# Expert frames gathered as quarter rows and turned by VectorE in 32x32 squares

### What does this kernel compute?

```python
def grouped_moe(h, router_w, router_b, w1, w3, w2):
    ...                      # scores, best group, top 2 experts in it, gates
    order = jnp.argsort(flat_e)
    ...                      # each expert's frames are padded to whole blocks
    h_pad = jnp.concatenate([hf, jnp.zeros((1, D), h.dtype)], axis=0)[tok_pad].reshape(nb, MOE_BLOCK, D)

    def expert_block(args):
        hb, e = args
        return (jax.nn.silu(hb @ w1[e]) * (hb @ w3[e])) @ w2[e]

    y_pad = lax.map(expert_block, (h_pad, block_expert)).reshape(rows, D) * gate_pad[:, None]
    out = jnp.zeros((n + 1, D), h.dtype).at[tok_pad].add(y_pad)[:n]
```

### What was edited?

Each frame's row of `h` is seen as four quarters of 256 values. Four indexed transfers per block replace the one: transfer r brings, to partition 32q+j, quarter q of the frame in row 32r+j of the block (1 KB each, 512 pieces per block). One VectorE transpose, which turns each 32x32 square on its own, then writes `xT` from it. TensorE's eight transposes, their two PSUM banks and the two copies out of them are gone. GpSimd waits for the VectorE transpose before it gathers into that buffer again. In `mix` the index table has four columns per block: the last TensorE step of the numbering makes two 128x128 products instead of two 128x64 ones, two VectorE operations instead of one cast write the indices, and three small VectorE operations and an iota are prepared earlier.

```diff
-def gather_frames(eng, io, keep, s, index):
-
-    eng.indirect_dma_start(out=keep["e_x"][:, s, :], out_offset=None, in_=io["h"][:, :],
-                           in_offset=bass.IndirectOffsetOnAxis(ap=index, axis=0),
-                           bounds_check=ROWS - 1, oob_is_err=False).then_inc(keep["e_x_loaded"][s], 16)
+def gather_pieces(eng, io, keep, s, index):
+
+    for r in range(QUARTERS):
+        eng.indirect_dma_start(out=keep["e_x"][:, s, r, :], out_offset=None,
+                               in_=io["h"].rearrange("t (q c) -> (t q) c", q=QUARTERS),
+                               in_offset=bass.IndirectOffsetOnAxis(ap=index[:, r:r + 1], axis=0),
+                               bounds_check=ROWS * QUARTERS - 1, oob_is_err=False).then_inc(keep["e_x_loaded"][s], 16)
...
 mix, SyncE:
-            sp.wait_ge(keep["e_x_loaded"][0], 16)
+            sp.wait_ge(keep["e_x_loaded"][0], 64)
             first_row(0, 0, "w3")
             second_row(0, "w3")
...
 mix, TensorE:
-            eng.matmul(frames_back[0:HALF_ROWS, 0:BLOCKS], stack[:, :], sums[:, 0:BLOCKS], start=True, stop=True)
-            eng.matmul(frames_back[HALF_ROWS:P, 0:BLOCKS], stack[:, :], sums[:, BLOCKS:HALF_BLOCKS], start=True, stop=True)\
-               .then_inc(frames_summed, 1)
+            for r in (0, 1):
+                mm = eng.matmul(frames_back[:, r * HALF_BLOCKS:(r + 1) * HALF_BLOCKS],
+                                stack[:, r, :, :].rearrange("p q j -> p (q j)"), sums[:, :], start=True, stop=True)
+            mm.then_inc(frames_summed, 1)
...
 mix, VectorE:
-            eng.tensor_copy(keep["frame_of"][:, :], frames_back[:, 0:BLOCKS]).then_inc(frames_known, 1)
+            for lane in (0, 1):
+                back = frames_back[:, 0:2 * HALF_BLOCKS].rearrange("p (r n) -> p n r", r=2)[:, lane * BLOCKS:(lane + 1) * BLOCKS, :]
+                eng.scalar_tensor_tensor(out=keep["piece_of"][:, :, 2 * lane:2 * lane + 2], in0=back, scalar=float(QUARTERS),
+                                         in1=quarter[:, :].unsqueeze(2).broadcast_to([P, BLOCKS, 2]),
+                                         op0=ALU.mult, op1=ALU.add).then_inc(frames_known, 1)
...
 experts, GpSimd:
-                    eng.wait_ge(*xpe.after("xT1", 2 * j + s))
+                    eng.wait_ge(*xdve.after("xT", 2 * j + s))
                     hold(eng, held)
...
-                    gather_frames(eng, io, keep, s, idx[:, s:s + 1])
+                    gather_pieces(eng, io, keep, s, idx[:, s, :])
...
 experts, TensorE:
-            def turn_x(b, s, j):
-                eng.wait_ge(x_loaded[s], 16 * (j + 1))
-                for half in (0, 1):
-                    eng.wait_ge(*(xdve.after("xT1", b - 1) if half else xact.after("xT0", b - 1)))
-                    for k in range(4):
-                        mm = eng.transpose(XT[half][:, k * P:(k + 1) * P], x[:, s, 4 * half + k:D:KD], ident)
-                    mm.then_inc(*xpe.done(f"xT{half}"))
...
-                if following:
-                    turn_x(b + 1, 1 - s, j + s)
                 if not first:
                     second(b - 1, *before(s, j), place_of(b - 1))
...
 experts, ScalarE:
-            def copy_x(b, s):
-                eng.wait_ge(*xpe.after("xT0", b))
-                eng.wait_ge(*pe.after("h3", b - 2))
-                eng.copy(xT[:, s, 0:4, :], XT[0][:, :].rearrange("p (k t) -> p k t", k=4)).then_inc(*xact.done("xT0"))
...
 experts, VectorE:
-            def copy_x(b, s):
-                eng.wait_ge(*xpe.after("xT1", b))
+            def turn_x(b, s, j):
+                eng.wait_ge(x_loaded[s], 64 * (j + 1))
                 eng.wait_ge(*pe.after("h3", b - 2))
-                eng.tensor_copy(xT[:, s, 4:8, :], XT[1][:, :].rearrange("p (k t) -> p k t", k=4))\
-                   .then_inc(*xdve.done("xT1"))
+                eng.transpose(xT[:, s, :, :].rearrange("p k (r t) -> p r k t", r=QUARTERS),
+                              x[:, s, :, :].rearrange("p r (i k) -> p r k i", k=KD)).then_inc(*xdve.done("xT"))
...
             def body(b, s, j, first=False, following=True):
+                if following:
+                    turn_x(b + 1, 1 - s, j + s)
                 if not first:
                     turned(b - 1)
                 eng.wait_ge(*act.after("a", b))
                 eng.wait_ge(*pe.after("h3", b))
                 eng.tensor_tensor(g[:, :], a[:, :], H3[:, :], ALU.mult).then_inc(*dve.done("g"))
-                if following:
-                    copy_x(b + 1, 1 - s)
```

More of the change, by code:

```diff
@@ L37 @@
 BLOCKS = HALF_BLOCKS // 2
+QUARTERS = 4
+QUARTER = P // QUARTERS
+PIECE = D // QUARTERS
 ALPHA = 2.0 ** 0.25
@@ L108, in constants @@
     sb("row", [P, TILES, 2], I32)
-    sb("frame_of", [P, BLOCKS], I32)
     info = sb("block_info", [1, 3, HALF_BLOCKS], I32)
@@ L2356, in mix @@
         col_i, col, clear = sb("d_col_i", [P, 2], I32), sb("d_col", [P, 2]), sb("d_clear", [P, 2])
-        stack = sb("d_stack", [P, HALF_ROWS])
+        at_i, quarter_i, quarter = sb("d_at_i", [P, 1], I32), sb("d_quarter_i", [P, 1], I32), sb("d_quarter", [P, 1])
+        stack = sb("d_stack", [P, 2, QUARTERS, QUARTER])
         rank_i, part_i = sb("d_rank_i", [P, N2], I32), sb("d_part_i", [P, 2, N2], I32)
@@ L2367, in mix @@
         in_row = sb("d_in_row", [P, N2, HALF_ROWS])
-        sums = sb("d_sums", [P, HALF_BLOCKS])
+        sums = f[:, 0:HALF_BLOCKS]
         info_row, frames, frames_back = FT, HT[0], HT[1]
@@ L2448, in _ @@
             eng.wait_ge(numbered, 6)
+            eng.iota(at_i[:, :], pattern=[[0, 1]], base=0, channel_multiplier=1).then_inc(numbered, 1)
+            eng.wait_ge(numbered, 7)
             eng.memset(frame[NEW:2 * NEW, 2 * NT:N2], 0.0).then_inc(numbered, 1)
-            eng.wait_ge(numbered, 7)
+            eng.wait_ge(numbered, 8)
             eng.memset(frame[DH:P, 2 * NT:N2], 0.0).then_inc(numbered, 1)
-            eng.wait_ge(numbered, 8)
+            eng.wait_ge(numbered, 9)
             eng.wait_ge(*dve.after("z1", NT - 2))
@@ L2459, in _ @@
             eng.wait_ge(stored[1], 16 * (NT // 2 + 1))
-            eng.wait_ge(frames_known, 1)
-            gather_frames(eng, io, keep, 0, keep["frame_of"][:, 0:1])
+            eng.wait_ge(frames_known, 2)
+            gather_pieces(eng, io, keep, 0, keep["piece_of"][:, 0, :])
         @block.tensor
@@ L2646, in prepare @@
                 eng.wait_ge(padded, 1)
-                eng.wait_ge(numbered, 8)
-                at(eng.tensor_tensor(stack[:, :], keep["ident"][:, 0:HALF_ROWS], keep["ident"][:, HALF_ROWS:P], ALU.add))
+                eng.wait_ge(numbered, 9)
+                halves = [keep["ident"][:, o:o + HALF_ROWS].rearrange("p (r j) -> p r j", r=2).unsqueeze(2)
+                          .broadcast_to([P, 2, QUARTERS, QUARTER]) for o in (0, HALF_ROWS)]
+                at(eng.tensor_tensor(stack[:, :, :, :], halves[0], halves[1], ALU.add))
+                at(eng.tensor_scalar(quarter_i[:, :], at_i[:, :], 5, None, ALU.arith_shift_right))
+                at(eng.tensor_copy(quarter[:, :], quarter_i[:, :]))
                 at(eng.memset(clear[:, 0:1], 0.0))
@@ L2828, in experts @@
         KE = DE // P
-        XT = [ctx.enter_context(nc.psum_tensor(f"e_XT{b}", [P, 512], F32)) for b in range(2)]
         H1 = ctx.enter_context(nc.psum_tensor("e_H1", [P, 512], F32))
@@ L2838, in experts @@
         upper, lower = slice(0, HALF_ROWS), slice(HALF_ROWS, P)
-        idx = sb("e_idx", [P, 2], I32)
+        idx = sb("e_idx", [P, 2, QUARTERS], I32)
         x = keep["e_x"]
@@ L2851, in experts @@
         held, sp_held = sem("e_pool_held"), keep["e_sp_held"]
[L2853 to L2856, removed]
+        xdve = Steps(sem("e_x_dve_steps"), ["xT"], ahead=2)
+        pe = Steps(sem("e_pe_steps"), ["h1", "h3"], ahead=2)
         act = Steps(sem("e_act_steps"), ["a"])
@@ L2920, in _ @@
             pool.begin(eng)
-            gather_frames(eng, io, keep, 1, keep["frame_of"][:, 1:2])
+            gather_pieces(eng, io, keep, 1, keep["piece_of"][:, 1, :])
             with eng.Fori(0, PAIRED - 1) as j:
                 for s in (0, 1):
-                    eng.wait_ge(*xpe.after("xT1", 2 * j + s))
+                    eng.wait_ge(*xdve.after("xT", 2 * j + s))
                     hold(eng, held)
-                    eng.tensor_copy(idx[:, s:s + 1], keep["frame_of"][:, bass.ds(2 * j + s + 2, 1)])\
+                    eng.tensor_copy(idx[:, s:s + 1, :], keep["piece_of"][:, bass.ds(2 * j + s + 2, 1), :])\
                        .then_inc(*pool.done("idx"))
@@ L2931, in _ @@
                     hold(eng, held)
-                    gather_frames(eng, io, keep, s, idx[:, s:s + 1])
+                    gather_pieces(eng, io, keep, s, idx[:, s, :])
         @block.tensor
         def _(eng):
-            xpe.begin(eng)
             pe.begin(eng)
@@ L2984, in body @@
                 place = place_of(b)
-                eng.wait_ge(*xact.after("xT0", b))
-                eng.wait_ge(*xdve.after("xT1", b))
```

(19 more changed lines are left out.)

### What did one profiled run look like?

One profiled execution on the slowest core, in us unless ns is written; L12 is line 12 of the kernel. 1 busy time (PEld: TensorE's weight loads), 2 busy tenths in 40 slices (PEclk: granted clock), 3 DMA queues, 4 the chain that ended last, 5 costly groups with the idle time before them and its releaser, 6 DMA issues. The chain is left out here.

```text
span 3700.9 us, 76830 instructions
## 1 busy us (share of the span) xinstructions
PE 3555.2 (96%) x30173; PEld 2171.1 (59%) x30174; DVE 1617.1 (44%) x3567; ACT 964.3 (26%) x1798; POOL 230.0 (6%) x350
## 2 busy tenths in 40 slices
PE   9999979999999999979999999969999999999998
PEld 5555558989898988855555655543333333333333
DVE  1222226676767676757777435551111111111118
ACT  3333323333333333235555401110000000000003
POOL 0000010000000000011110000000000000000006
PEclk9999999999999999989999999979999999999999
DMA  6222230000000000021011532246667567643437
GB/s 231 77 79 87 81 86 8 11 19 11 19 11 19 11 19 11 14 89 57 13 50 58 183 105 86 98 160 255 249 249 288 206 264 284 266 181 140 161 115 299
DMA packets 146575, 430.56 MB, mean 116 GB/s; under 512 B 30712, under 2 KB 78976, under 8 KB 134016
## 3 DMA queue, kind: packets, MB, share of 16 engines
q1 hardware_dynamic: 127776, 359.27, 26.3%
q0 software_dynamic: 11616, 42.21, 3.2%
q10 hardware_dynamic: 6912, 25.17, 1.8%
HBM read 750.99 MB, written 78.27 MB: 224 GB/s over the span
## 5 line engine op out<-in xcount | busy, mean ns | idle before, releaser
L794 PE MATMUL rp_pa<-r_xT,w_rwkv 128*128 128x128 f32 x3808 | 479.4, 280 | 10.9 <-DMA r_xT<-scratch_xT 10.9
L307 PE MATMUL fp<-f_w,f_xT 128*128 128x411 f32 (+1 forms) x1360 | 483.9, 511 | 2.2 <-ACT f_xT L374 2.2
L794 PEld LDWEIGHTS rp_pa<-r_xT,w_rwkv 128*128 128x128 f32 x3808 | 445.6, 192 | 38.1 <-issue 27.0
L307 PEld LDWEIGHTS fp<-f_w,f_xT 128*128 128x128 f32 x1360 | 253.8, 191 | 199.8 <-issue 197.2
L2960 PE MATMUL e_H<-rows_in,e_xT 128*64 128x512 f32 x768 | 345.3, 603 | 15.0 <-DMA rows_in<-in_moe_w 13.3
L2961 PE MATMUL e_H<-fy,e_xT 128*64 x768 | 345.2, 603 | 0.0
L2979 PE MATMUL e_Y<-e_w,e_gT 128*64 128x512 f32 x768 | 339.8, 595 | 1.0 <-DMA e_w<-in_moe_w 1.0
L2980 PE MATMUL e_Y<-e_w,e_gT 128*64 x768 | 339.8, 595 | 0.0
L2961 PE MATMUL e_H<-e_w,e_xT 128*64 x768 | 339.8, 595 | 0.0
L2960 PE MATMUL e_H<-shared,e_xT 128*64 128x512 f32 x768 | 339.8, 595 | 0.0
L2960 PEld LDWEIGHTS e_H<-rows_in,e_xT 128*64 128x64 f32 x768 | 106.5, 139 | 232.0 <-issue 212.2
(11 more groups left out here) (443 smaller groups left out, 5562.6 us busy)
## 6 DMA issues: line engine op xcount, KB each, us to landing
e_w<-in_moe_w SPq DMA_DIRECT2D x144, 2048.0 KB
fy<-in_moe_w SPq DMA_DIRECT2D x48, 2048.0 KB
rows_in<-in_moe_w SPq DMA_DIRECT2D x48, 2048.0 KB
shared<-in_moe_w SPq DMA_DIRECT2D x48, 2048.0 KB
scratch_ypad<-e_y ACTq DMA_DIRECT2D x48, 512.0 KB, 2.6
scratch_xT<-f_xT SPq DMA_DIRECT2D x17, 512.0 KB, 5.3
r_xT<-scratch_xT SPq DMA_DIRECT2D x17, 512.0 KB, 3.8
scratch_h<-m_h SPq DMA_DIRECT2D x17, 512.0 KB, 2.6
```

Source lines behind the costliest of these rows:

```text
L307: mm = eng.matmul(A[n][:, 0:width], xT[:, t % 2, k, :], w[:, k, CUTS[n]:CUTS[n + 1]], start=(k == 0), stop=(k == KD - 1))
L794: mm = eng.matmul(pre_bank(bank)[:, f * P:(f + 1) * P], w[:, d, (i + f) * P:(i + f + 1) * P], xT[:, slot, d, :], start=(d == 0), stop=(d = ...
```

### How fast was the old version?

| | before |
|---|---|
| time, median of 3 runs | 3702.49 us (3701.44 to 3706.17) |
| span of the profiled execution | 3700.9 us |
| mean granted TensorE clock | 0.980 |
| PE busy | 3555.2 us (96%) |
| DVE busy | 1617.1 us (44%) |
| ACT busy | 964.3 us (26%) |
| POOL busy | 230.0 us (6%) |
| DMA | 430.56 MB, mean 116 GB/s |

### What was expected?

TensorE was taken to bound the experts' stage (busy 393.67 of 400 us). From 3702 us, 56 saved by the transposes, 8 given back in weight waits and 4 at the stage's start gave 3658 us, range 3643 to 3684.

### Did it help?

Change in run time: -1.4%.

| | before | after |
|---|---|---|
| time, median of 4 runs | 3703.99 us (3701.44 to 3706.17) | 3653.39 us (3651.03 to 3655.76) |
| ratio to before, 95% interval | | 0.9861 [0.9847, 0.9875] |
| span of the profiled execution | 3700.9 us | 3653.6 us |
| mean granted TensorE clock | 0.980 | 0.979 |
| PE, DVE, POOL busy | 3555.2, 1617.1, 230.0 us | 3496.6, 1678.7, 374.1 us |

A forecast was written before the change was run, and what follows sets the result against it.

The forecast's parts named there:

- main mechanism: Experts' stage, between h3 and y: removing TensorE's eight transposes saves 1.19 us a block, 47 times, 56 us.
- the give-back: TensorE in the experts' stage: saved time turns into waiting for a new expert's weights, and packets compete; 8 us in all.
- VectorE's transpose: One per block, during TensorE's h1 (6.9 us): estimated 1 to 4 us; up to some 6 us delays nothing.
- the first part: Blocks waiting for new weights, and a few barely in time: the 1.19 us turns into waiting; within the 8 us.
- The packets: Gathers in the experts' stage: four times as many, smaller packets compete with the weights; within the 8 us.
- The later start of the stage: Start of the experts' stage: three more gather issues delay the frames and w3 loads; 4 us added.
- the 3 us forecast: Start of the stage: three more issues put the frames and the w3 loads some 3 us later.
- the sum: Whole kernel: 3702 - 56 + 8 + 4 = 3658 us.
- VectorE's transpose about balances TensorE's in the first block: Start of the stage: VectorE's transpose takes about as long as the TensorE transposes it replaces.
- The feared way to a slower kernel: 1 KB gathers make weights late in most blocks, 1.5 us over the 1.19 saved: near 3718 us; slower by over 0.2%: 0.04.

### Why was the prediction right?

The prediction was 3658 us (3643 to 3684); the kernel took 3653.39 us, 50.6 us less than before. Direction, size and main mechanism held; one of its reasons for the give-back did not, and part of the closeness is luck, as shown below.

**The main cause: TensorE lost eight transposes per block, and the stage goes at TensorE's pace.** In each block the frames of the next one were turned between two rows of products: h3, with the weights w3, and y, with w2 (h1, with w1, opens a block). The first product of y started 1.62 us after the last of h3 before, and starts 0.43 us after it now, as the next product of a row does: 1.19 us in each of 47 blocks is 55.9 us. With the changed kernel otherwise as it is and eight transposes of a constant put back on TensorE, read by nobody, the kernel took 3699.8 us, 46.4 us more than without them. With VectorE's turning alone, frames gathered in whole rows as before (so that the experts worked on permuted values, with all transfers and products in place), it took 3652.2 us; with the four quarter-row gathers alone 3707.2 us, a ratio to before of 1.0006 [0.9995, 1.0018]. So the gain is the turning's, and the quarter rows are what makes a turning in 32x32 squares give the right layout, at little or no price.

**VectorE's transpose was put at 1 to 4 us and off the path.** It took 2.03 us, 97.5 us for all 48, where the copies of 0.69 us that it replaces on VectorE took 33.2 us. It made TensorE wait only once, in the first block. The Trainium skill gives the 32x32 transpose in the Vector Engine (DVE) Microarchitecture Reference, section 3.8, as sustaining "one element per cycle per lane", and VectorE's clock in VectorE: DVE Perf Modes, Specifications, as 0.96 GHz; by that, 1024 elements are an estimated 1.07 us. The trace does not agree for this form: 2031 ns, 1.98 ns an element, in f32 with an input that steps by 8 elements. The 4-byte type does not slow every VectorE instruction so: the f32 `tensor_tensor` of 128x1024 values in `mix`, with no step, took 1226 ns. But no run here used another form of the transpose, so whether the step, the 4-byte type or the transposing itself doubles its time is open.

**The give-back was put at 8 us for weights that come late, and was 9.6 us of waits and 1.3 us at the lower clock.** In four blocks TensorE already waited for w1 of the lower half's next expert (the buffer `rows_in`); it now waits longer in these and in two more, 22.9 us for 13.3 us. That load is issued behind the product that still uses the old weights. From its issue TensorE needs about 11.2 to 11.5 us to reach the product that uses the new ones, where it needed 12.4 to 12.8 us, so a load that comes late is waited for longer. This makes 4 x 1.19 = 4.8 us, and the two new waits are 0.9 and 0.5 us. The other 3.5 us are loads that themselves took longer: from issue to the product that waited, the four took 15.5, 15.7, 15.0 and 17.2 us before and 16.6, 17.4, 15.0 and 17.9 us after. The forecast named the first part (1.19 us in each such block and in a few more) and put the rest down to packets. With a block of the kernel before made 3.5 us longer instead, by 32 transposes of a constant, the waits fell from 13.3 to 3.7 us; with the transposes' load put back on the changed kernel, from 22.9 to 15.7 us. Sums by what was changed, one profile each:

| waits for rows_in, us | turned by TensorE | turned by VectorE |
|---|---|---|
| one gather of whole rows | 13.3 | 19.6 |
| four gathers of quarter rows | 15.9 | 22.9 (again: 22.4) |

By this table two thirds go with the shorter block (6.3 and 7.0 us) and one third with the quarter rows (2.6 and 3.3 us). The second share is not shown. The loads' own times differ as much between kernels that gather whole rows: the four sum to 63.4 us before, to 63.9 us with the turning alone changed, and to 67.5 us in the kernel before with eight more transposes per block; with quarter rows they sum to 64.3 to 66.8 us. One profile of each kernel can't tell a share of 3 us from that, and the same wait was 5.4 us in one profile of the changed kernel and 4.1 us in the other.

**The packets were a wrong reason.** The forecast had four times as many, smaller packets competing with the weights. The line of the gathers' queue in the two profiles, before and then after, says otherwise (packets, MB, share of 16 engines):

```profile
q0 software_dynamic: 11616, 42.21, 3.2%
```

```profile
q0 software_dynamic: 13920, 42.22, 3.3%
```

There are 2304 packets more, 48 in each of 48 blocks, all under 512 B: the page counts 33016 of these for 30712 before, 2304 more, and packets under 2 KB grew by the same 2304 (78976 to 81280), so that none of 1 KB came along. That is 16 small ones for each of three more transfers. The trace shows them with 4 bytes each, and the frames themselves in 128 packets of 4096 bytes per block, before as after, although they are now gathered in 1 KB pieces. This agrees with the Trainium skill, DMA: Bandwidth & Descriptors, SWDGE vs HWDGE vs iDMA, where a packet may hold many descriptors and is preferably up to 4096 B. How the quarter rows then lengthen the waits for weights, if they do, no run shows.

**The later start of the stage was put at 4 us and cost 1.6 us.** Three more issues of gathers (1.0 us each and 0.3 us between them) held back the turning of the first frames by 2.3 us and the load of w3 behind them by 2.5 us, near the 3 us forecast; why the 3 us became 4 in the sum the prediction doesn't say. The step that was mis-sized is that VectorE's transpose about balances TensorE's in the first block: turning took 2.07 us to the first product, where TensorE with its two copies took 2.77 us.

**Left out of the sum** were three small gains, 4.2 us together: the first pair of y is followed 0.43 us later, not 0.48 us (2.4 us in all); a wait for ScalarE's copy in block 1 is gone (0.8 us); and the end of the kernel is 1.0 us shorter. So the forecast was 2.4 us too high at the start and 4.2 us here, and 2.9 us too low in what is given back: that these errors cancel in part is luck. By the two profiled executions the gain was 47.3 us, by the medians 50.6 us, and that difference lies within the interval of the ratio. The feared way to a slower kernel, weights late in most blocks, did not come about: they were late in six of 48.

### What carries over to other kernels?

Where one engine is busy 98% of a stage at full clock, price a change by the gap between the starts of the instructions on either side of what leaves it, not by the durations of what leaves: 1.62 - 0.43 us here, times the blocks. Then look for waits that are already there on the same engine, and for those that are just hidden. Each can grow by what its period loses, and by more where the load itself gets slower: 1.2 to 2.9 us here for a period 1.24 us shorter. A fifth of the gain went back that way, 10.9 of 58.3 us. A layout that spreads the quarters of a row over the four groups of 32 partitions lets VectorE's 32x32 transpose stand in for a full one, with no data packet more (but three more issues of about 1 us each on GpSimd for every block).

### What did the runs show of the hardware that had not been expected?

- Between two rows of products, eight f32 128x128 transposes cost TensorE 1.19 us when the data was read in steps of 8 elements (weight loads of 193 ns, matmuls of 276 ns) and 1.12 us with a contiguous constant (weight loads of 140 ns). With the same constant behind other transposes they cost 0.88 us. And a 64-column product behind transposes was followed by the next after 0.48 us, not 0.43 us. So the change from one kind of work to the other has a price of its own here, some 0.24 us for eight transposes and 0.05 us behind them.
- A wait can cost more than itself. In the kernel before, h1 took 8.7 to 8.8 us from its first product to the end of its last behind the waits of 3.1, 3.2 and 4.8 us, at a mean granted clock of 0.81, and 7.1 us at a clock of 1.00 behind the wait of 2.2 us. Single products right behind a wait took up to 1.12 us where others take 0.59 us, which is TensorE's lower clock of 1.2 GHz against 2.4 GHz. It is no matter of the wait's length alone: behind one of 3.4 us in the changed kernel h1 took 7.1 us at 1.00, and behind one of 2.4 us in the kernel with the quarter-row gathers alone 8.8 us at 0.81. In the stage's first block the mean clock was 0.72 before and 0.78 after. With the waits down to 3.7 us, h1's products were busy 6.3 us less. But in the kernels with 13 to 23 us of waits h1's busy time went from 345.3 to 349.1 us and did not follow their sum, so the 1.3 us that the changed kernel shows above before is within that scatter. That the clock falls when TensorE idles is also what the Trainium skill states (TensorE: Matmul & The Clock Gate, Part 1).
- 512 gathered pieces of 1 KB travelled in as many data packets (of 4096 bytes) as 128 of 4 KB, at nearly the same share of the DMA engines (3.3% and 3.2% of the span).
